# Two modulation vectors' rows moved from TensorE to VectorE inside the scan

## The chip, the cores and the metric

One Trainium2 chip; the kernel runs as one program on its 8 NeuronCores. Each core computes its own eighth of the latent positions and repeats what all cores need. Nothing is exchanged between cores. The metric is the device time of the slowest core in microseconds. Engines: PE (TensorE), DVE (VectorE), ACT (ScalarE), POOL (GpSimd), and SP, which here only issues DMAs.

## What is computed

A hybrid diffusion block in float32. Six modulation vectors of 2048 elements come from one matrix product with the conditioning vector:

```python
def modulation(cvec, w_ada, b_ada):
    m = jnp.matmul(jax.nn.silu(cvec), w_ada) + b_ada
    return jnp.split(m[..., None, :], N_MOD, axis=-1)

sh1, sc1, g1, sh2, sc2, g2 = modulation(c, ada_w[l], ada_b[l])
zl = jnp.matmul(xl * (1.0 + sc1) + sh1, w_in[l])
# three mixers on column groups of zl: gated MLP, bidirectional RWKV-7 scan, attention
mix_l = jnp.matmul(jnp.concatenate([ya_l, yb_l, yc_l], axis=-1), w_out[l])
xl = layer_norm(ALPHA * xl + g1 * mix_l, ln1_g[l], ln1_b[l])
xl = layer_norm(ALPHA * xl + g2 * sq_relu_mlp(xl * (1.0 + sc2) + sh2, w_up[l], w_down[l]),
                ln2_g[l], ln2_b[l])
```

The last two vectors, `sc2` and `g2`, are vectors 4 and 5. They are needed only after the scan. Their weights are 32 tiles ("whole rows") of 128 x 2048 float32, 1 MB each.

## The kernel before

The order of the work is written out by hand: each engine has one program, executed in order, and semaphores tie the programs together. The stages are: modulation vectors 0 and 1 and the input projection; attention (with vectors 2 and 3 computed meanwhile); the gated MLP; the features of six head pairs; **the scan**, a loop `for j in range(BPAIRS)` over these six pairs; the output projection together with the last links of the chain; and the MLP, which streams 128 MB of `w_up` and `w_down` per core.

In iteration j of the scan, PE, ACT and DVE walk through `FIRST_STAGE`, 18 steps n = 0 to 17 (inv, vt, gk, rr, gv, invT, at). Behind steps 1 to 10 stand the ten links of the sequential `chain` of the pair before: c1 to c3, then o0 to o6; the last ends in `own` on DVE (a TENSOR_REDUCE). After the 18 steps come three groups zz, w, bk (DVE copies each bk bank out of PSUM into `stack_bk`), then one ACT copy ("second heads") that needs all five bk copies, then three groups tr, nk (DVE reads each), and last rc, which DVE adds to `RH`; then `gated` finishes the pair before. Products rotate over PSUM banks 0 to 5, the chain has bank 6, the modulation rows have bank 7.

The whole rows are used in pairs 1 to 4, eight per pair. SP loads row i into slot i % 8 of `rring2` by `whole_row`. In SP's order the eight loads of pair j stand behind `load_vectors(j + 1)`, whose last load needs ("rc", j - 1) to have been added by DVE: they are issued when pair j - 1 has ended. PE takes them in `row_piece`: four products of 32 x 512 each, accumulated over four rows. After every fourth row ACT copies the bank to `row_turning`, PE turns it (`quarter_turned`), DVE adds the bias (`quarter_added`). In pair 1 the first load waits for all stored features of the stage before (`features_stored`), because its slots overlap them. The first row is wanted by PE after step n = 6 (`ROW_AFTER`).

At the end, SP loads 13 pieces of `w_out` when all rows have been used; the rest of the weight stream waits for the end of pair 5, for slots, and for two gate vectors that ACT writes to DRAM element by element.

Of the kernel before, what the change touches and what calls it, by code (L numbers as in the profile page):

```python
# [28 lines left out]
P = 128  # L29
# [37 lines left out]
ROW_AFTER, ROWS_TURNED_AFTER = (6, 9, 12, 14), 17  # L67
# [96 lines left out]
def product_ends():  # L164
# [4 lines left out]
    for n in range(ROWS_WHOLE // 4):  # L169
        ends["mr", n] = (3, 4 * n + 3)  # L170
# [10 lines left out]
def bank_uses():  # L181
# [54 lines left out]
    def rows(n):  # L236
        add(("mr", n), 7, "s")
        add(("mt", n), 7, "v")

    for j in range(BPAIRS):  # L240
# [5 lines left out]
        if 1 <= j <= ROWS_WHOLE // 8:  # L246
            rows(2 * j - 2)
# [54 lines left out]
def build_block(nc, ada, adarows, adaquarters, wst, wq, wvu, wrg, w_out, w_up, w_down, tokens, xtok, small_both, small_first, small_par, small_taps,  # L302
                small_cmask, small_amix, small_masks, small_lncol, bias, lnrows, loraw, lorab, out):
    with ExitStack() as es:
# [134 lines left out]
        row_turning = raw2[RING2][:, 0:512]  # L439
# [51 lines left out]
        def there(eng, key):  # L491
            if key in ENDS:
                stream, n = ENDS[key]
                eng.wait_ge({1: used1, 2: used2, 3: R["rows"]}[stream], n + 1)
            else:
                eng.wait_ge(filled[USES[key][0]], USES[key][1])
# [99 lines left out]
        def whole_row(eng, i):  # L596

            if i >= RINGW:
                eng.wait_ge(R["rows"], i - RINGW + 1)
            eng.dma_start(rring2[i % RINGW], adaquarters[i]).then_inc(rowld2[i % RINGW], 16)  # L600

        @block.sync
        def _(sp):
# [126 lines left out]
            def piece2(n):  # L730
# [4 lines left out]
                elif slot == RING2:  # L735
                    there(sp, ("mt", ROWS_WHOLE // 4 - 1))
# [11 lines left out]
            for j in range(1, BPAIRS):  # L748
# [14 lines left out]
                else:  # L763
# [3 lines left out]
                    sp.wait_ge(R["rows"], ROWS_WHOLE)  # L767
# [71 lines left out]
        def _(pe):  # L839
# [67 lines left out]
            def modulation_sum(c):  # L907

                key = ("ms", c)
                pe.wait_ge(used_dve, 2 * KT * (c - 1))  # L910
                bank = fill(key)
                for k in range(KT):
                    for h, hs in enumerate(heads):
                        at = P * k + HD * h
                        mm = pe.matmul(bank[hs, k:k + 1], racc[:, at:at + HD], one_col, start=True, stop=True)
# [157 lines left out]
            def row_piece(i):  # L1073

                pe.wait_ge(rowld2[i % RINGW], 16 * (i // RINGW) + 16)
                key, part = ("mr", i // 4), i % 4
                bank = fill(key) if part == 0 else banks[USES[key][0]]
                for u in range(4):
                    mm = pe.matmul(bank[32 * u:32 * u + 32, :], csil32[:, 4 * part + u, :], rring2[i % RINGW][:, 512 * u:512 * u + 512],  # L1079
                                   start=part == 0, stop=part == 3)  # L1080
                mm.then_inc(R["rows"], 1)

            def quarter_turned(n):

                key = ("mt", n)
                bank = fill(key)
                for x in range(4):
                    mm = pe.matmul(bank[:, 2 * x:2 * x + 2], row_turning[:, P * x:P * x + P], partial_sum, start=True, stop=True)
                mm.then_inc(full(key), 1)

# [142 lines left out]
            for j in range(BPAIRS):  # L1233
                rows = 8 * j - 8 if 1 <= j <= ROWS_WHOLE // 8 else None
                for n, ((name, g), _) in enumerate(FIRST_STAGE):
# [42 lines left out]
                if rows is not None:  # L1278
                    quarter_turned(rows // 4 + 1)
# [73 lines left out]
        def _(act):  # L1353
# [202 lines left out]
            def quarter_summed(n):  # L1556

                if n:
                    there(act, ("mt", n - 1))
                take(("mr", n), row_turning)  # L1560

            for j in range(BPAIRS):
                with_rows = 1 <= j <= ROWS_WHOLE // 8
                for n, ((name, g), reader) in enumerate(FIRST_STAGE):
                    if reader == "s" and (j or n >= EARLY):
                        take_first(j, name, g)
                    if with_rows and n + 1 == ROWS_TURNED_AFTER:
                        quarter_summed(2 * j - 2)
# [26 lines left out]
                if with_rows:  # L1595
                    quarter_summed(2 * j - 1)
# [7 lines left out]
            ready(act, ("ms", 2), ("mt", ROWS_WHOLE // 4 - 1))  # L1604
# [29 lines left out]
        def _(dve):  # L1634
# [380 lines left out]
            def quarter_added(n):  # L2015

                key, (c, q) = ("mt", n), divmod(n, 4)
                at = KT * (4 + c) + 4 * q
                V.tensor_tensor(modv[:, 4 + c, 4 * q:4 * q + 4, 0], use(dve, key)[:, 0:8].rearrange("p (k s) -> p k s", s=2)[:, :, 0],
                                adab_s[:, at:at + 4], ALU.add).then_inc(copy_done(key), 1)  # L2020

            for j in range(BPAIRS):
                with_rows = 1 <= j <= ROWS_WHOLE // 8
# [5 lines left out]
                if with_rows:  # L2029
                    quarter_added(2 * j - 2)  # L2030
                for g in range(3):
                    for f in TURNED_BEFORE[g]:
                        key, last_one = ("bk", j, f), instances_turned(f)[-1]
                        cols = slice(2 * T * 4 * f, 2 * T * (last_one + 1))
                        V.tensor_copy(stack_bk[:, cols], use(dve, key)[:, 0:cols.stop - cols.start]).then_inc(copy_done(key), 1)
                    if j and g == 1:
                        centred(j - 1)
# [212 lines left out]
```

## Time and profile before

| | |
|---|---|
| median of 2 runs | 1648.03 us (1646.71 to 1649.35) |
| profiled execution | 1646.32 us, of which 1644.5 us are the slowest core's span |
| spans of the 8 cores | 1614.8 to 1644.5 us |
| core 1: PE / DVE / ACT / POOL busy | 77% / 40% / 18% / 22% of the span |
| mean granted TensorE clock, core 1 | 0.906 |
| HBM traffic | 218 GB/s over the span |

All times in the text are on core 1, counted from the start of its span. The shares are averages over stages with different limits; the scan runs from about 900 to 1197 us.

### The profile page before, as it was taken

How to read it: one execution, taken by the hardware profiler on the slowest of the kernel's cores; microseconds unless marked ns; L12 is line 12 of the kernel's file. 1: busy time of each engine (PE TensorE's matmuls, PEld its weight loads, DVE VectorE, ACT ScalarE, POOL GpSimd, SP SyncE). 2: the span in 40 equal slices, each digit the busy share in tenths (PEclk: the TensorE clock that was granted, in tenths of full speed). 3: DMA queues.
4: the chain of work that ended last, by engine and by line, in shares of the span. 5: the costliest groups of instructions: out<-in, count | busy, mean ns of one | idle time of the engine just before them, and what ended most of it. 6: DMA issues, size and time to landing. Idle time of an engine off the chain costs nothing.

```text
span 1644.5 us, 25408 instructions; the slowest of 8 cores (1614.8 to 1644.5 us)
## 1 busy us (share of the span) xinstructions
PE 1268.0 (77%) x10925; PEld 863.9 (53%) x10925; DVE 656.9 (40%) x1062; ACT 292.3 (18%) x533; POOL 369.7 (22%) x436
## 2 busy tenths in 40 slices
PE   3578899999889998898835398888587666666665
PEld 0246788998489887787525276667432111111111
DVE  0115665664663678877944133444132000000001
ACT  0114311113610331232112033222200000000000
POOL 1100233440041047866966600000000000000000
PEclk9679999999989999999858599998788999899999
DMA  9985866665812234323235366786759999999996
GB/s 300 323 289 219 294 217 223 233 217 171 281 49 64 57 120 131 122 68 108 80 100 171 120 230 235 277 282 206 170 112 339 338 339 339 335 341 340 340 343 253
DMA packets 110863, 360.65 MB, mean 219 GB/s; under 512 B 47180, under 2 KB 50776, under 8 KB 84128
## 3 DMA queue, kind: packets, MB, share of 16 engines
q1 hardware_dynamic: 89608, 300.08, 56.0%
q10 hardware_dynamic: 21144, 58.95, 10.9%
q8 instruction: 87, 1.43, 0.4%
q14 instruction: 24, 0.20, 0.0%
HBM read 336.92 MB, written 22.07 MB: 218 GB/s over the span
## 4 chain that ended last, share of the span: by engine, by line
PE 36%; DMA 36%; POOL 15%; issue 6%; DVE 5%; ACT 1%; SPq 1%; ACTq 0%; DVEq 0%; POOLq 0%
DMA buf<-w_up 14%; DMA buf<-w_down 10%; POOL buf L835 8%; POOL buf L834 7%; DMA buf<-ada 6%; PE bank L863 5%; PE bank L864 5%; PE bank L865 5%; PE bank L1053 3%; DMA buf<-diagonal_blocks 2%; PE bank L1216 2%; PE bank L1079 2%; PE bank L950 1%; PE bank L1070 1%; DMA turned_inverse_blocks<-buf 1%
## 5 line engine op out<-in xcount | busy, mean ns | idle before, releaser
L1216 PE MATMUL bank<-buf 128*64 128x512 f32 x1152 | 286.2, 623 | 130.2 <-DMA buf<-w_down 66.0
L863 PE MATMUL bank<-buf 128*128 128x330 f32 (+1 forms) x832 | 300.9, 362 | 4.4 <-DVE buf L1805 2.7
L864 PE MATMUL bank<-buf 128*128 128x330 f32 (+1 forms) x832 | 292.1, 351 | 0.0
L865 PE MATMUL bank<-buf 128*128 128x330 f32 (+1 forms) x832 | 291.4, 350 | 0.0
L1216 PEld LDWEIGHTS bank<-buf 128*64 128x64 f32 x1152 | 73.4, 140 | 327.6 <-DMA buf<-w_down 117.6
L863 PEld LDWEIGHTS bank<-buf 128*128 128x128 f32 x832 | 162.5, 195 | 26.6 <-issue 10.9
L864 PEld LDWEIGHTS bank<-buf 128*128 128x128 f32 x832 | 163.0, 196 | 9.0
L865 PEld LDWEIGHTS bank<-buf 128*128 128x128 f32 x832 | 162.4, 195 | 9.3
L2071 DVE TENSOR_TENSOR buf<-bank,buf 128x512 f32<-128x512 f32 x4 | 2.8, 692 | 392.0 <-PE bank L1216 391.9
L812 POOL CAST buf<-buf 128x1024 fp32r<-128x1024 f32 x30 | 39.2, 1307 | 387.0 <-DMA buf<-wst 387.0
L835 POOL TENSOR_TENSOR buf<-buf 68x30 f32<-68x30 f32 (+9 forms) x180 | 121.6, 676 | 14.1
L834 POOL TENSOR_TENSOR buf<-buf 68x30 f32<-68x30 f32 (+9 forms) x180 | 115.2, 640 | 14.1
L1053 PE MATMUL bank<-buf 64*64 64x64 f32 x2328 | 89.4, 232 | 28.2 <-DVE buf L1922 13.6
L1703 DVE TENSOR_TENSOR buf<-buf 128x1024 fp32r<-128x1024 f32 (+2 forms) x70 | 79.3, 1151 | 78.1 <-ACT buf L1365 77.7
L1053 PEld LDWEIGHTS bank<-buf 64*64 64x64 f32 x2328 | 81.6, 146 | 46.2 <-issue 23.3
L1691 DVE SCALAR_TENSOR_TENSOR buf<-buf 128x1024 f32<-128x1024 f32 x60 | 94.2, 1609 | 26.5 <-DMA buf<-adarows 26.4
L1358 ACT COPY buf<-bank 128x384 f32<-128x384 f32 (+3 forms) x106 | 47.7, 465 | 284.0 <-PE bank L1053 80.8
L950 PE MATMUL bank<-buf 128*32 128x512 f32 x256 | 49.3, 861 | 57.8 <-DMA buf<-ada 57.8
L814 POOL TENSOR_TENSOR buf<-buf 128x1024 fp32r<-128x1024 f32 x30 | 79.8, 2661 | 2.4
L1365 ACT CAST buf<-buf 128x1024 fp32r<-128x1024 f32 (+2 forms) x70 | 66.7, 974 | 33.7 <-DMA buf<-wvu 10.3
L1619 ACT ACTIVATE buf<-bank 128x512 f32<-128x512 f32 x8 | 4.8, 597 | 300.6 <-PE bank L1216 300.6
L1079 PE MATMUL bank<-buf 128*32 128x512 f32 x256 | 34.1, 617 | 27.0 <-DMA buf<-adaquarters 27.0
(236 smaller groups left out, 1404.4 us busy)
## 6 DMA issues: line engine op xcount, KB each, us to landing
buf<-w_up SPq DMA_DIRECT2D x64, 1024.0 KB, 32.8
buf<-w_down SPq DMA_DIRECT2D x64, 1024.0 KB, 32.8
buf<-ada SPq DMA_DIRECT2D x32, 1024.0 KB, 10.6
buf<-adaquarters SPq DMA_DIRECT2D x32, 1024.0 KB, 16.1
buf<-adarows ACTq DMA_DIRECT2D x60, 512.0 KB, 6.0
buf<-wst SPq DMA_DIRECT2D x52, 512.0 KB, 4.5
buf<-w_out SPq DMA_DIRECT2D x16, 1024.0 KB, 18.2
scaled_keys<-buf ACTq DMA_DIRECT2D x24, 544.0 KB, 5.0
```

Source lines behind the costliest of these rows:

```text
L814: G.tensor_tensor(wl[slot], raw[slot], wh[slot].bitcast(F32), ALU.subtract).then_inc(split_p, 1)
L834: step(G.tensor_tensor(part, a[:, k + 1:, k:k + 1].to_broadcast(shape), a[:, k:k + 1, 0:k].to_broadcast(shape), ALU.mult))
L835: step(G.tensor_tensor(a[:, k + 1:, 0:k], a[:, k + 1:, 0:k], part, ALU.add))
L863: pe.matmul(dst, wh[slot][:, c], high, start=k == 0, stop=False)
L864: pe.matmul(dst, wh[slot][:, c], rest, start=False, stop=False)
L865: mm = pe.matmul(dst, wl[slot][:, c], high, start=False, stop=k == KT - 1)
L1053: mm = pe.matmul(bank[hs, T * n:T * n + T], lhs[hs, left(i)], rhs[hs, right(i)], start=True, stop=True)
L1079: mm = pe.matmul(bank[32 * u:32 * u + 32, :], csil32[:, 4 * part + u, :], rring2[i % RINGW][:, 512 * u:512 * u + 512], start=part == 0, st ...
L1216: mm = pe.matmul(dst[hs, :], lhs, piece[:, columns(b, h)], start=first, stop=last_one)
L1365: S_.copy(wh[slot][:, w], raw[slot][:, w]).then_inc(high_a, 1)
L1691: ins = V.scalar_tensor_tensor(part, rring[i % RINGR], csil[:, k, 0:1], part, ALU.mult, ALU.add)
L1703: V.tensor_tensor(wl[slot][:, w], raw[slot][:, w], wh[slot][:, w].bitcast(F32), ALU.subtract).then_inc(split_v, 1)
```

## The change

DVE multiplies each half row (128 x 1024) by the silu value of each partition and adds it to an accumulator `racc2` (the slot that `row_turning` was part of). That is 64 instructions, 16 in each of pairs 1 to 4. PE then only sums over the partitions, with 32 products of one column per vector (`modulation_sum`, until now used for vectors 2 and 3), at the end of pairs 2 and 4. The 32 `row_piece` and 8 `quarter_turned` of PE are gone, and so are the 8 copies of ACT and the 8 additions of DVE. The rows' layout in DRAM changes with it, not their size or the order of loads on SP.

```diff
-ROW_AFTER, ROWS_TURNED_AFTER = (6, 9, 12, 14), 17
+HALF_AFTER = (0, 11, 12, 13, 14, 15, 16, 17)
+SUMMED_AT = {2: 4, 4: 5}
...
             if i >= RINGW:
-                eng.wait_ge(R["rows"], i - RINGW + 1)
-            eng.dma_start(rring2[i % RINGW], adaquarters[i]).then_inc(rowld2[i % RINGW], 16)
+                eng.wait_ge(R["rows"], 2 * (i - RINGW) + 2)
+            eng.dma_start(rring2[i % RINGW], adalater[i]).then_inc(rowld2[i % RINGW], 16)
...
-                    if rows is not None and n in ROW_AFTER:
-                        row_piece(rows + ROW_AFTER.index(n))
-                    if rows is not None and n == ROWS_TURNED_AFTER:
-                        quarter_turned(rows // 4)
...
-                    if rows is not None:
-                        for i in ((4,), (5,), (6, 7))[g]:
-                            row_piece(rows + i)
...
-                if rows is not None:
-                    quarter_turned(rows // 4 + 1)
+                if j in SUMMED_AT:
+                    modulation_sum(SUMMED_AT[j])
...
+            def half_added(s):
+                i, h = divmod(s, 2)
+                c, k = divmod(i, KT)
+                part, row = (a[:, PIECE * h:PIECE * h + PIECE] for a in (racc2, rring2[i % RINGW]))
+                dve.wait_ge(rowld2[i % RINGW], 16 * (i // RINGW) + 16)
+                if k == 0:
+                    if c:
+                        there(dve, ("ms", 4))
+                    ins = V.tensor_scalar(part, row, csil[:, k, 0:1], None, ALU.mult)
+                else:
+                    dve.wait_ge(R["rows"], s - 1)
+                    ins = V.scalar_tensor_tensor(part, row, csil[:, k, 0:1], part, ALU.mult, ALU.add)
+                ins.then_inc(R["rows"], 1)
...
+                halves_left = iter(range(16 * j - 16, 16 * j) if 1 <= j <= ROWS_WHOLE // 8 else ())
...
+                    if n in HALF_AFTER:
+                        for s in halves_left:
+                            half_added(s)
+                            break
```

The same three lines follow every copy of a bk bank and every nk. Before `rc`, DVE has `modulation_columns(SUMMED_AT[j])` in pairs 2 and 4.

**DVE at the start of pair 2.** L1973 (L1932 in the changed kernel) reads the first links of the chain; L2013 (L1972) ends `gated`. Before:

```order
L2048 TENSOR_TENSOR buf<-bank,buf 128x128 [waits bank_5_filled]
L2009 RECIPROCAL buf<-buf 128x64 [waits scan_late,bank_6_copied_by_scalar]
L2010 TENSOR_TENSOR buf<-buf 128x64 [waits scan_steps]
L2011 TENSOR_SCALAR buf<-buf 128x64 [waits scan_steps]
L2012 TENSOR_TENSOR buf<-buf 128x64 [waits scan_steps]
L2013 TENSOR_TENSOR buf<-buf 128x64 [waits scan_steps]
L1973 SCALAR_TENSOR_TENSOR buf<-bank,buf 128x64 [waits bank_4_copied_by_vector,bank_6_filled,bank_2_copied_by_vector,bank_0_copied_by_vector]
```

The changed kernel at the same place:

```order
L2023 TENSOR_TENSOR buf<-bank,buf 128x128 [waits bank_5_filled]
L1968 RECIPROCAL buf<-buf 128x64 [waits scan_late,bank_6_copied_by_scalar]
L1969 TENSOR_TENSOR buf<-buf 128x64 [waits scan_steps]
L1970 TENSOR_SCALAR buf<-buf 128x64 [waits scan_steps]
L1971 TENSOR_TENSOR buf<-buf 128x64 [waits scan_steps]
L1972 TENSOR_TENSOR buf<-buf 128x64 [waits scan_steps]
L1986 SCALAR_TENSOR_TENSOR buf<-buf 128x1024 [waits scan_rows,whole_rows_slot_0_loaded]
L1932 SCALAR_TENSOR_TENSOR buf<-bank,buf 128x64 [waits bank_4_copied_by_vector,bank_6_filled,bank_2_copied_by_vector,bank_0_copied_by_vector]
```

A half row, with a wait on the pair's first load, now stands between `gated` and the first link of the chain.

**DVE in the later part of pair 2**, from invT over the bk copies to the first group of tr and nk. Before:

```order
L1883 COPY buf<-bank 32x5x32 [waits bank_2_filled] x2
L2019 TENSOR_TENSOR buf<-bank,buf 128x4 [waits bank_7_filled]
L2035 COPY buf<-bank 128x512 [waits bank_2_filled]
L2035 COPY buf<-bank 128x512 [waits bank_5_filled]
L2035 COPY buf<-bank 128x512 [waits bank_0_filled]
L2002 SCALAR_TENSOR_TENSOR buf<-bank,buf 128x64 [waits bank_6_filled]
L2035 COPY buf<-bank 128x512 [waits bank_3_filled]
L2035 COPY buf<-bank 128x128 [waits bank_4_filled]
L2040 TENSOR_TENSOR buf<-bank,buf 128x384 [waits bank_5_filled]
L2043 TENSOR_TENSOR buf<-bank,buf 128x384 [waits bank_0_filled]
```

The changed kernel (L2004 is the bk copy, L1986 the half row, L2012 and L2015 are tr and nk):

```order
L1842 COPY buf<-bank 32x5x32 [waits bank_2_filled] x2
L1986 SCALAR_TENSOR_TENSOR buf<-buf 128x1024 [waits scan_rows,whole_rows_slot_2_loaded] x2
L1986 SCALAR_TENSOR_TENSOR buf<-buf 128x1024 [waits scan_rows,whole_rows_slot_3_loaded] x2
L2004 COPY buf<-bank 128x512 [waits bank_2_filled]
L1986 SCALAR_TENSOR_TENSOR buf<-buf 128x1024 [waits scan_rows,whole_rows_slot_4_loaded]
L2004 COPY buf<-bank 128x512 [waits bank_5_filled]
L1986 SCALAR_TENSOR_TENSOR buf<-buf 128x1024 [waits scan_rows,whole_rows_slot_4_loaded]
L2004 COPY buf<-bank 128x512 [waits bank_0_filled]
L1986 SCALAR_TENSOR_TENSOR buf<-buf 128x1024 [waits scan_rows,whole_rows_slot_5_loaded]
L1961 SCALAR_TENSOR_TENSOR buf<-bank,buf 128x64 [waits bank_6_filled]
L2004 COPY buf<-bank 128x512 [waits bank_3_filled]
L1986 SCALAR_TENSOR_TENSOR buf<-buf 128x1024 [waits scan_rows,whole_rows_slot_5_loaded]
```

Four halves stand ahead of the first bk copy and one behind each; three more (not shown) stand behind invT's copies and the end of the chain, and one behind each nk.

**PE at the end of pair 2.** Before, L1276 is the last nk, L1284 rc:

```order
L1276 MATMUL bank<-buf 64x64 x9
L1088 MATMUL bank<-buf 128x2 [waits bank_7_copied_by_scalar]
L1088 MATMUL bank<-buf 128x2 x3
L1284 MATMUL bank<-buf 64x64 [waits bank_5_copied_by_vector,bank_2_copied_by_vector]
L1284 MATMUL bank<-buf 64x64 x3
```

The changed kernel (L1246 is the last nk, L1254 rc):

```order
L1246 MATMUL bank<-buf 64x64 x9
L911 MATMUL bank<-buf 64x1 [waits bank_7_copied_by_vector,scan_rows]
L911 MATMUL bank<-buf 64x1 x31
L1254 MATMUL bank<-buf 64x64 [waits bank_5_copied_by_vector,bank_2_copied_by_vector]
L1254 MATMUL bank<-buf 64x64 x3
```

The sum over partitions waits for the pair's last half row (`scan_rows`) and stands ahead of rc.

## Rows read from the trace of the kernel before

**Rows 1.** Busy time of each engine in scan pairs 2 and 5.

```profile
core 1: us, PE busy (x) PEld busy (x) DVE busy (x) ACT busy (x) POOL busy (x), PEclk, DMA share, GB/s
982.70:1031.10 48.40, 43.03 (x913) 33.61 (x912) 20.33 (x56) 14.48 (x33) 0.00 (x0) 0.93 0.73 245
...
1129.90:1181.00 51.10, 37.95 (x803) 34.55 (x802) 18.28 (x51) 13.40 (x31) 0.00 (x0) 0.80 0.83 257
```

**Rows 2.** Order of time, SP's queue: start us, us, what was issued.

```profile
936.98 5.65 SPq L600 DMA_DIRECT2D buf<-adaquarters  x8
...
977.49 1.28 SPq L672 DMA_DIRECT2D buf<-scaled_keys  x3
...
983.16 6.06 SPq L600 DMA_DIRECT2D buf<-adaquarters  x8
...
1124.71 13.73 SPq L746 DMA_DIRECT2D buf<-w_out  x13
```

**Rows 3.** The whole rows' first loads, issue to landing: pair 1, then pair 3.

```profile
DMA to landing us min/median/max: 6.3/6.3/6.3
...
DMA to landing us min/median/max: 8.7/8.7/8.7
```

**Rows 4.** DVE in order of time: end of pair 1, pair 2, end of pair 4.

```profile
977.10 0.56 DVE L2040 TENSOR_TENSOR buf<-bank,buf 128x384 f32<-128x384 f32 x1 [2.52 <-PE bank L1269]
...
982.48 0.29 DVE L2048 TENSOR_TENSOR buf<-bank,buf 128x128 f32<-128x128 f32 x1 [0.23 <-PE bank L1284]
...
984.89 0.48 DVE L1973 SCALAR_TENSOR_TENSOR buf<-bank,buf 128x64 f32<-128x64 f32 x2
...
1002.63 1.03 DVE L1998 TENSOR_REDUCE buf<-buf 128x64 f32<-128x512 f32 x1
...
1022.16 0.89 DVE L2035 COPY buf<-bank 128x512 f32<-128x512 f32 x2 [2.87 <-PE bank L1070]
...
1129.63 0.29 DVE L2048 TENSOR_TENSOR buf<-bank,buf 128x128 f32<-128x128 f32 x1 [0.23 <-PE bank L1284]
```

**Rows 5.** PE in order of time: pair 1's first row, its tr, then pair 2.

```profile
943.37 1.93 PE L1079 MATMUL bank<-buf 128*32 128x512 f32 x8 [27.01 <-DMA buf<-adaquarters]
...
976.15 0.92 PE L1269 MATMUL bank<-buf 64*64 64x64 f32 x24 [0.43 <-ACT buf L1594]
...
987.07 0.69 PE L1178 MATMUL bank<-buf 64*64 64x64 f32 x8
...
994.70 1.06 PE L1079 MATMUL bank<-buf 128*32 128x512 f32 x8
...
1009.10 1.05 PE L1088 MATMUL bank<-buf 128*128 128x2 f32 x8 [0.47 <-ACT buf L1358]
```

**Rows 6.** What the attention stage shows of half rows and of one partition sum.

```profile
L1691 DVE SCALAR_TENSOR_TENSOR buf<-buf x60: 1270/1284/3426, 191.2 to 374.5; 128x1024 f32<-128x1024 f32 x60
...
L1688 DVE TENSOR_SCALAR buf<-buf x4: 742/748/2978, 188.5 to 285.7; 128x1024 f32<-128x1024 f32 x4
...
277.07 2.03 PE L915 MATMUL bank<-buf 128*64 128x1 f32 x64
```

**Rows 7.** Busy time by stretch: two of pair 2, their two counterparts in pair 5.

```profile
985.40:1003.70 18.30, 15.69 (x350) 12.23 (x350) 9.53 (x28) 2.63 (x6) 0.00 (x0) 0.84 1.00 345
1003.70:1023.10 19.40, 17.16 (x346) 12.92 (x342) 5.18 (x13) 9.22 (x22) 0.00 (x0) 1.00 0.50 180
...
1132.80:1150.00 17.20, 12.40 (x246) 11.42 (x245) 9.46 (x27) 2.21 (x5) 0.00 (x0) 0.75 0.98 332
1150.00:1171.10 21.10, 16.76 (x378) 15.45 (x378) 5.15 (x12) 9.14 (x22) 0.00 (x0) 0.84 0.75 292
```

**Rows 8.** After the scan: ACT's gate stores, SP's queue, the chain that ended last.

```profile
1197.30 1.32 ACTq L1602 DMA_DIRECT2D gate_rows<-buf  x2
...
1221.70 23.93 SPq L743 DMA_DIRECT2D buf<-w_up  x13
...
1227.31 33.53 DMA buf<-w_up
```

More of the change, by code:

```diff
@@ L168, in product_ends @@
         ends[key] = (1, PLACE[kind, g, 7])
-    for n in range(ROWS_WHOLE // 4):
-        ends["mr", n] = (3, 4 * n + 3)
     ends["wo", 1] = (2, KT - 1)
@@ L299, with build_block @@
 TAPS = 2 * NCK + 1
-def build_block(nc, ada, adarows, adaquarters, wst, wq, wvu, wrg, w_out, w_up, w_down, tokens, xtok, small_both, small_first, small_par, small_taps,
+def build_block(nc, ada, adarows, adalater, wst, wq, wvu, wrg, w_out, w_up, w_down, tokens, xtok, small_both, small_first, small_par, small_taps,
                 small_cmask, small_amix, small_masks, small_lncol, bias, lnrows, loraw, lorab, out):
@@ L493, in there @@
                 stream, n = ENDS[key]
-                eng.wait_ge({1: used1, 2: used2, 3: R["rows"]}[stream], n + 1)
+                eng.wait_ge({1: used1, 2: used2}[stream], n + 1)
             else:
@@ L735, in piece2 @@
                 elif slot == RING2:
-                    there(sp, ("mt", ROWS_WHOLE // 4 - 1))
+                    there(sp, ("ms", 5))
                 elif RING2 < slot < RING2 + FREED_EARLY:
@@ L766, in _ @@
                     ready(sp, ("rr", last - 1, 0))
-                    sp.wait_ge(R["rows"], ROWS_WHOLE)
+                    sp.wait_ge(R["rows"], 2 * ROWS_WHOLE)
                     for n in range(RING2 + 1):
@@ L907, in modulation_sum @@
             def modulation_sum(c):
-                key = ("ms", c)
-                pe.wait_ge(used_dve, 2 * KT * (c - 1))
+                key, sums = ("ms", c), racc if c < 4 else racc2
+                if c < 4:
+                    pe.wait_ge(used_dve, 2 * KT * (c - 1))
+                else:
+                    pe.wait_ge(R["rows"], 2 * KT * (c - 3))
                 bank = fill(key)
@@ L914, in modulation_sum @@
                         at = P * k + HD * h
-                        mm = pe.matmul(bank[hs, k:k + 1], racc[:, at:at + HD], one_col, start=True, stop=True)
+                        mm = pe.matmul(bank[hs, k:k + 1], sums[:, at:at + HD], one_col, start=True, stop=True)
                 mm.then_inc(full(key), 1)
@@ L1071, in keys_turned @@
                 mm.then_inc(full(key), 1)
[L1073 to L1089, printed above, removed]
             def first_product(j, name, g):
@@ L2035, in _ @@
                         V.tensor_copy(stack_bk[:, cols], use(dve, key)[:, 0:cols.stop - cols.start]).then_inc(copy_done(key), 1)
+                        for s in halves_left:
+                            half_added(s)
+                            break
                     if j and g == 1:
@@ L2044, in _ @@
                                     pp[:, j, a:b, None].to_broadcast([P, b - a, T]), ALU.mult).then_inc(copy_done(key), 1)
-                if with_rows:
-                    quarter_added(2 * j - 1)
+                    for s in halves_left:
+                        half_added(s)
+                        break
+                if j in SUMMED_AT:
+                    modulation_columns(SUMMED_AT[j])
                 key = ("rc", j)
@@ L2186 @@
         adarows=vectors[2:4].reshape(2 * KT, P, D),
-        adaquarters=vectors[4:6].reshape(2, 4, 4, P, 4, 512).transpose(0, 4, 1, 3, 2, 5).reshape(2 * KT, P, D),
+        adalater=vectors[4:6].reshape(2 * KT, P, D),
         wst=tiles(w_in)[order].reshape(2 * NTILES, P, PIECE),
```

34 lines of the change are left out of this document (6 added, 28 removed).

## The prediction

> **What bounds the kernel now.** First the page's slices: from 1240 us to the end the DMA share is 1.0, so that last stage runs at the speed of the weight stream. The question is when this stream starts. The chain that ended last goes back from it to the scan: the stream's first bulk of `w_up` is issued at 1221.70 and PE waits 33.53 us for it from 1227.31; ahead of it stand the gate stores, which ACT issues at 1197.30, right behind pair 5 [rows 8]. So a microsecond in the scan is a microsecond at the end, one to one.
>
> Next, what bounds the scan. By busy time in pair 2 it is PE, 43 of 48.4 us, DVE only 20.3; pairs 3 and 4 read alike [rows 1]. That picture invites a gain. But it is a share, and the second look, at the order of time, shows that PE and DVE hand work to each other all along the chain. Pair 5 has no rows at all, and yet its counterpart stretches took 17.20 and 21.10 us against 18.30 and 19.40 in pair 2 [rows 7]. PE free of rows did not make that pair short. So I cost the change by the path, not by busy time.
>
> Marks of one pair (pair 2): rc is added until 982.77; the first link c1 is done at 985.37; `own` ends at 1003.66; the last bk copy ends at 1023.05 [rows 4]. Between bk and rc I use pair 1: tr starts at 976.15, rc is done 982.77, 6.6 us [rows 4, 5]. From rc of pair 1 (982.77) to rc of pair 4 (1129.92) are 147.15 us, 49.05 us a pair.
>
> **What goes.** PE loses eight row pieces of about 1.0 us (1.06 as the row shows, pipelined) and two turns of 1.05 us per pair: 10 us of PE a pair, 40 us in all [rows 5]. ACT loses two copies a pair; its 14.5 us of 49 never bound, so that is nothing.
>
> **What comes.** Sixteen half rows a pair. In the attention stage the same instruction has a median of 1.284 us, in 60 of them; the upper end, 3.4 us, falls where POOL works too, and POOL is idle in the scan [rows 1, 6]. So 16 x 1.28 = 20.5 us of DVE a pair on top of 20.3: 41 of 49 us. Two of the 64 that matter here (the first half of vector 4 and of vector 5) are TENSOR_SCALARs of 0.75 us.
>
> The Trainium skill (VectorE: DVE Perf Modes, "Mode 1× (REGULAR) — the baseline") gives one result per cycle at 0.96 GHz for such an operation, an estimate of 1.07 us for 1024 columns. The row has 1.28 us. By the page's figure the time would come out some 9 us lower (11 halves on the path x 0.21 x 4); the trace has a duration, so it decides.
>
> **Step 1, the start of a pair.** The first half row stands ahead of c1 on DVE and waits for a load that SP issues only after rc: 983.16, that is 0.39 us after 982.77 [rows 2, 4]. It lands 6.3 us (pair 1) to 8.7 us (pair 3) later [rows 3]. I take 6.4: in pair 1 no vectors were ahead of it in the queues, and in the changed kernel the vectors (issued at 977.49, 5.3 us before rc) go out relatively earlier since the stretch behind them grows (steps 3 and 4). Then 1.28 for the half, 0.2 for two handoffs, 0.48 for c1. So c1 is done 0.39 + 6.4 + 1.28 + 0.2 + 0.48 = 8.7 us after rc instead of 2.6. Queued behind the waiting half are the whole chain on DVE, and on PE c2, which needs c1's copy, and everything behind c2. **+6.1 us.**
>
> **Step 2, c1 to own.** Before 18.3 us [rows 7]. The two row pieces in it that lie on the path go (2.0). PE reached c2 only at 987.07, 1.7 us after c1; now inv is long done and c2 follows at once (1.5). So 14.8; with some waits on instructions taken up by the pause, 13.7. Pair 5 measures it from the other side: 17.2 us without rows, less 1.5 for c2 and some 1.2 for such a wait, 14.5. I take 14.4. **-3.9 us.**
>
> **Step 3, own to the last bk copy.** Before 19.4 us, of which DVE is busy 5.18 [rows 7]. Eleven halves stand in it now: 11 x 1.28 + 5.18 = 19.3, with about 0.05 us between instructions 20.2. PE would need less, 17.16 minus four row pieces and one turn, about 12, so DVE is the bound and PE waits. **+0.8 us.** The wait for the second heads (1.5 us) stays.
>
> **Step 4, tr to rc.** PE delivers tr and nk in some 0.9 us each [rows 5]; DVE now needs 0.56 for tr [rows 4], as much for nk, and 1.28 for a half in each group, 2.4 against PE's 1.7. Start to rc: 0.95 + 3 x 2.4 + 0.3 for rc, with 0.3 of gaps, = 8.8 against 6.6. **+2.2 us.**
>
> A pair is then 8.7 + 14.4 + 20.2 + 1.5 + 8.8 = 53.6 us. Against pair 2 alone that is the +5.2 of the four steps; against the mean of three pairs, 49.05, it is +4.5. I take the mean, three times (pairs 2 to 4), less 0.5 for pair 3's short first half: **+13**. The bounds of a pair come from the same rows: with 13.7 in step 2 it is 52.9, with a landing of 8.7 and pair 5's 17.2 and 21.1 it is 59.6.
>
> **Step 5, the partition sum**, pairs 2 and 4: PE starts it only when the last half is done; 2.03 us on PE [rows 6] and an estimated 0.4 for DVE's addition and the handoffs, and all of it ahead of rc: +2.4 each, **+4.8**. (At half clock the same instructions would cost some 1.5 us more.)
>
> **Step 6, pair 1.** Its first load waits for the features and is issued at 936.98; PE had by then gone on to n = 6 and had the row at 943.37 [rows 2, 5]. Now DVE stops at n = 0: the chain from c1 onward starts behind the landing. 943.3 + 0.1 + 0.75 + 0.1 + 0.48 = 944.7; + 14.4 + 20.2 + 1.5 + 8.8 = 989.6 for rc, before 982.77: **+6.8**.
>
> Pair 5 has no rows. The `w_out` pieces wait for the last half: before they were issued at 1124.71, 5.2 us ahead of rc, now at rc [rows 2, 4]. They are 13.6 MB, some 41 us at the 332 GB/s that these stretches reach at best [rows 7], and are first used when pair 5 is over, some 67 us after rc [rows 8], so the delay is covered, with 25 us left. I put pair 5 at 0, with 4 us either way.
>
> Sum: 13 + 4.8 + 6.8 = 24.6 us. On the profiled execution's 1646.3 us this gives 1671; its time is 1.7 us below the median of the runs shown, so **1672 us**, 1.5% slower.
>
> **Rivals.**
>
> *The clock falls too.* PE at its two levels, 1.2 and 2.4 GHz: in pair 2 the granted clock was 0.93 on average, in pair 5, without the dense row products, 0.80 [rows 1]; its stretches ran at 0.75 and 0.84 [rows 7]. If pairs 1 to 4 take pair 5's full times there, that is 17.2 - 14.4 = 2.8 and 21.1 - 20.2 = 0.9 us more each, with the sum at half clock (1.5 twice) 4 x 3.7 + 3 = 18 us: **1690 us**. For it speaks pair 5; against it, that DVE is the bound in step 3, where slower PE hides. The Trainium skill (TensorE: Matmul & The Clock Gate, "HAM oscillation — how this bites in real kernels") says that a PE which waits for data between short bursts falls back to half rate and starts each burst cold. The trace agrees at one place: the pause at c2 in pair 2 sits in a stretch of clock 0.84.
>
> *A gain, the other side.* The halves fit DVE's idle time and PE's 10 us a pair are on the path. DVE waited 28 of 48 us in pair 2 [rows 1]. Then 4 x 10 us less 2.4 twice: about **1613 us**. Against it stands step 1: it decides at the point where the first load lands later than 2.1 us after rc, and no load landed in under 6.3 us. If only that wait were absent, steps 2 to 4 would give -0.9 a pair and step 5 still +4.8: some **1649**, no change.
>
> *The waits shift on other cores.* The slowest core's pair 5 loses time to traffic of its neighbour in some executions; where the cores draw closer together or apart, some 10 us may come or go. That widens my range, not its middle: **1660 to 1684**.
>
> *The change does something else than it says.* All rows are still loaded once, in the same order; I see no room for it.
>
> **How the numbers follow.** Forecast (1660 to 1681): 0.58. Clock or contention on top (over 1681): 0.27. Step 1 smaller than I think, near no change (1630 to 1660): 0.09. The gain: 0.06. The range leaves out the gain and the outer ends: 1657 to 1690. Beyond 2%, about what a measurement of this kernel can tell from no change, are 1615 and 1681: faster 0.05, same 0.66, slower 0.29.
>
> **What would show it.** In the changed profile DVE's first half row of pairs 2 to 4 starts 6 to 9 us after rc, released by the DMA, with PE idle before its second chain link; in pair 1 that link comes at about 945. `own` to last bk copy is a nearly full DVE; pairs take about 54 us; DVE's halves have a mean of 1.28 us. I am wrong if the first load lands early, if halves cost 1.6 us or more beside DMA traffic, or if pairs shrink below 49 us.

## The result, and the profile after

The changed kernel takes **1669.78 us** in the median of 11 runs (1668.53 to 1692.62), the kernel before 1650.67 us in 10 runs (1646.71 to 1668.8) beside it. The ratio is 1.0124, with a 95% interval of 1.0086 to 1.0161: 1.2% slower, some 20 us. The interval leaves out no change, though the loss is less than the 2% from which the forecast would call it slower. The forecast was 1672 us, 24 us above the kernel before. Medians are over all executions and ratios over the fast ones alone (those in which no die ran long at a lowered clock), so that the median lies high where many were slow (e6, e8), and the marks of e5 are those of cores 0 to 3 alone. The profiled execution took 1675.66 us. Its slowest core is now core 0; before it was core 1.

From the page of the changed kernel: span, busy times, four of the slices' lines, and the chain by engine.

```profile
span 1673.9 us, 25123 instructions; the slowest of 8 cores (1638.6 to 1673.9 us)
PE 1251.8 (75%) x10733; PEld 872.8 (52%) x10733; DVE 730.1 (44%) x1120; ACT 288.1 (17%) x525; POOL 371.4 (22%) x436
PE   3778698999799998889535267767778666666664
DVE  0133665664743877898832277657323000000001
PEclk9878999999989999999657677777888999999999
DMA  9986876665711234331236556663859999999996
DMA 36%; PE 33%; POOL 13%; DVE 8%; issue 6%; SPq 2%; ACT 2%; another core or an unknown queue 1%; ACTq 0%; DVEq 0%; POOLq 0%
```

DVE went from 40% to 44% of the span. That says nothing about time: it is a share of the whole span. Where the time sits is told by the chain of work that ended last. Here it is on core 0, from 930 to 1170 us, with start, length and what was waited for.

```profile
940.17 6.42 DMA buf<-adalater
...
993.61 7.62 DMA buf<-adalater
...
1050.59 2.03 PE bank L911 x64
1053.74 6.78 DMA buf<-adalater
...
1107.20 6.86 DMA buf<-adalater
...
1162.41 3.58 PE bank L911 x64
```

Six pieces, and they are two of the new costs: four loads of a pair's first row, 27.7 us together, which SP issues as rc is done (in pair 1 when the features are stored), and two sums over the partitions. The third is the half rows themselves, which hold 10.3% of this window's chain, some 25 us. In before, such a load took 6.3 to 8.7 us from issue to landing too [rows 3], but in pairs 2 to 4 nobody waited for it. Now DVE stops for it. These are DVE's rows at the start of pairs 2 and 3 (start, length, instruction, and in brackets the idle time ahead of it and who ended it).

```profile
994.58 0.23 DVE L1972 TENSOR_TENSOR buf<-buf 128x64 f32<-128x64 f32 x1
1001.25 1.28 DVE L1986 SCALAR_TENSOR_TENSOR buf<-buf 128x1024 f32<-128x1024 f32 x1 [6.44 <-DMA buf<-adalater]
1002.45 0.47 DVE L1932 SCALAR_TENSOR_TENSOR buf<-bank,buf 128x64 f32<-128x64 f32 x2
...
1060.54 0.75 DVE L1983 TENSOR_SCALAR buf<-buf 128x1024 f32<-128x1024 f32 x1 [4.95 <-DMA buf<-adalater]
1061.21 0.47 DVE L1932 SCALAR_TENSOR_TENSOR buf<-bank,buf 128x64 f32<-128x64 f32 x2
```

L1932 is c1, the first link of the chain. In before it followed the small instructions ahead of it without a pause (984.89 in [rows 4]); now a half row stands between, and this half waits 6.44 and 4.95 us. The half rows themselves cost what the attention stage showed [rows 6]:

```profile
L1986 DVE SCALAR_TENSOR_TENSOR buf<-buf x60: 1273/1277/1287, 965.3 to 1161.1; 128x1024 f32<-128x1024 f32 x60
  DMA buf<-adalater: 12.1, 2
```

Minimum, median and maximum are within 1.1%. The Trainium skill (VectorE: DVE Perf Modes, "The TRN2 errata — SBUF-src ops pay a fixed extra latency per instruction") counts a fixed term per instruction on top of a column per cycle and gives (N+151)/0.96 for an f32 tensor_tensor; an estimate from it for 1024 columns is 1.22 us. The trace has 1.277, so it agrees within 5%.

The busy time of each engine in stretches of core 0 (columns: stretch, its length, busy us and instructions by engine, granted clock, DMA share, GB/s). In order: start of pair 2, pair 2 from `own` to the last bk copy, start of pair 3, pair 3 from `own`, pair 4 from the last bk copy to rc with the sum.

```profile
993.20:1002.90 9.70, 0.83 (x26) 0.66 (x20) 3.12 (x9) 0.41 (x2) 0.00 (x0) 0.59 0.73 223
1020.40:1040.20 19.80, 14.51 (x299) 13.53 (x299) 18.36 (x25) 8.72 (x21) 0.00 (x0) 0.83 0.21 54
1053.30:1062.30 9.00, 5.23 (x87) 4.83 (x88) 2.72 (x9) 1.25 (x4) 0.00 (x0) 0.50 0.74 242
1075.80:1096.10 20.30, 14.84 (x325) 13.71 (x324) 17.78 (x24) 8.71 (x21) 0.00 (x0) 0.83 0.40 127
1151.00:1167.00 16.00, 12.17 (x210) 11.39 (x210) 8.21 (x13) 1.10 (x1) 0.00 (x0) 0.64 0.14 49
```

PE is busy 0.83 of 9.70 us at the start of pair 2. From `own` on, DVE is busy 18.36 of 19.80 us, as the forecast had it. But PE's clock is 0.83 there, where the same stretch before showed 1.00 on core 1 [rows 7]. One pair of one core overstates the fall: over the eight cores and pairs 2 to 4 the median granted clock is 0.92 before (0.78 to 1.00) and 0.83 after (0.77 to 0.91) from `own` to the last bk copy, and 1.00 before and 0.84 after from there to rc. And the sum at the end of pair 4 of core 0 meets half clock:

```profile
1152.60 1.55 PE L1239 MATMUL bank<-buf 64*64 64x64 f32 x24 [4.20 <-ACT buf L1555]
...
1162.41 3.58 PE L911 MATMUL bank<-buf 128*64 128x1 f32 x64 [2.23 <-DVE buf L1986]
```

The same sum took 2.03 us in the attention stage [rows 6]. The granted clock was at the lower level, 1.2 GHz, from 1152 us on, behind the pause of 4.20 us that a wait for ACT's copies left; it was full again from 1159 us, and fell once more at 1162.3 us, behind the 2.23 us in which PE waited for the last half row. This is not the usual case: of the sixteen sums in the scan (eight cores, pairs 2 and 4) ten took 2.03 us, two some 2.6 and four 3.58 us.

The lower clock from `own` on is seen in single products too. TensorE by line and shape in that stretch of pair 2, first after (core 0), then before (core 1), with count, busy us and mean ns:

```profile
L1049 PE MATMUL bank<-buf 64*64 64x64 f32 x136 | 5.4, 244 | 0.0
L1057 PE MATMUL bank<-buf 64*64 64x64 f32 x68 | 3.9, 313 | 0.0
```

```profile
L1053 PE MATMUL bank<-buf 64*64 64x64 f32 x136 | 4.6, 220 | 0.0
L1079 PE MATMUL bank<-buf 128*32 128x512 f32 x32 | 4.3, 605 | 0.0
L1061 PE MATMUL bank<-buf 64*64 64x64 f32 x68 | 2.5, 220 | 1.4 <-issue 1.4
```

The same 204 products take 9.3 us instead of 7.1 (in the median over the cores 8.9 instead of 7.1): of the 4.3 us that the 512-column row products took with them, some 2 came back.

One core can mislead, so the table takes the marks of each core from its order of time, and the median over the eight cores (for the four steps also over pairs 2 to 4). The last column is the whole scan to the end of pair 4: from the issue of the first whole rows to rc of pair 4.

| us | rc to c1 | c1 to `own` | `own` to last bk | bk to rc | pair 1 (issue to rc) | pairs 2, 3, 4, 5 | issue to rc 4 |
|---|---|---|---|---|---|---|---|
| before | 2.5 | 16.9 | 21.1 | 8.2 | 44.8 | 48.8, 48.8, 49.0, 54.7 | 191.9 |
| after | 8.2 | 14.7 | 19.6 | 13.1 | 51.6 | 57.8, 52.5, 57.7, 49.7 | 218.6 |

### The profile page after: what moved, and what is told of

Same layout as the page of the kernel before. It is cut to its first block, busy times and chain, and to the rows that moved or that the text cites. A ratio compares the mean times of both kernels' runs of the same rounds, so it can differ in the third digit from the quotient of the medians.

```text
span 1673.9 us, 25123 instructions; the slowest of 8 cores (1638.6 to 1673.9 us)
## 1 busy us (share of the span) xinstructions
PE 1251.8 (75%) x10733; PEld 872.8 (52%) x10733; DVE 730.1 (44%) x1120; ACT 288.1 (17%) x525; POOL 371.4 (22%) x436
## 4 chain that ended last, share of the span: by engine, by line
DMA 36%; PE 33%; POOL 13%; DVE 8%; issue 6%; SPq 2%; ACT 2%; another core or an unknown queue 1%; ACTq 0%; DVEq 0%; POOLq 0%
DMA buf<-w_up 12%; DMA buf<-w_down 10%; POOL buf L828 7%; POOL buf L827 6%; DMA buf<-ada 6%; PE bank L856 5%; PE bank L857 5%; PE bank L858 5%; PE bank L1194 4%; PE bank L1049 2%; DMA buf<-diagonal_blocks 2%; DMA buf<-adalater 2%; DMA buf<-adarows 2%; DVE buf L1986 1%; PE bank L1057 1%
## 5 line engine op out<-in xcount | busy, mean ns | idle before, releaser
L828 POOL TENSOR_TENSOR buf<-buf 68x30 f32<-68x30 f32 (+9 forms) x180 | 124.8, 693 | 14.1
L827 POOL TENSOR_TENSOR buf<-buf 68x30 f32<-68x30 f32 (+9 forms) x180 | 114.4, 636 | 14.1
L1650 DVE SCALAR_TENSOR_TENSOR buf<-buf 128x1024 f32<-128x1024 f32 x60 | 96.2, 1642 | 30.4 <-DMA buf<-adarows 30.3
L1049 PEld LDWEIGHTS bank<-buf 64*64 64x64 f32 x2328 | 85.0, 151 | 31.9 <-DVE buf L1881 14.9
L1328 ACT COPY buf<-bank 128x384 f32<-128x384 f32 (+1 forms) x98 | 43.6, 455 | 318.3 <-PE bank L1057 124.6
L946 PE MATMUL bank<-buf 128*32 128x512 f32 x256 | 50.4, 875 | 49.1 <-DMA buf<-ada 49.1
L1986 DVE SCALAR_TENSOR_TENSOR buf<-buf 128x1024 f32<-128x1024 f32 x60 | 75.7, 1278 | 12.5 <-DMA buf<-adalater 12.1
L1335 ACT CAST buf<-buf 128x1024 fp32r<-128x1024 f32 (+2 forms) x70 | 66.7, 974 | 31.2 <-DMA buf<-wvu 10.8
```

Of the source, the lines that this page charges most:

```text
L827: step(G.tensor_tensor(part, a[:, k + 1:, k:k + 1].to_broadcast(shape), a[:, k:k + 1, 0:k].to_broadcast(shape), ALU.mult))
L828: step(G.tensor_tensor(a[:, k + 1:, 0:k], a[:, k + 1:, 0:k], part, ALU.add))
L1049: mm = pe.matmul(bank[hs, T * n:T * n + T], lhs[hs, left(i)], rhs[hs, right(i)], start=True, stop=True)
L1335: S_.copy(wh[slot][:, w], raw[slot][:, w]).then_inc(high_a, 1)
L1650: ins = V.scalar_tensor_tensor(part, rring[i % RINGR], csil[:, k, 0:1], part, ALU.mult, ALU.add)
L1986: ins = V.scalar_tensor_tensor(part, row, csil[:, k, 0:1], part, ALU.mult, ALU.add)
```

## The experiments

All but one start from the changed kernel. Ratios are to the kernel before, run on the same chip (its median was 1655.14 us for e1 to e4, 1656.94 us for e5 to e8).

**e1: no half row ahead of c1.** The first half now stands behind step 11, and two stand behind step 17; the number of halves stays.

```diff
-HALF_AFTER = (0, 11, 12, 13, 14, 15, 16, 17)
+HALF_AFTER = (11, 12, 13, 14, 15, 16, 17, 17)
...
-                    if n in HALF_AFTER:
+                    for _ in range(HALF_AFTER.count(n)):
```

> The changed kernel, but no half row stands ahead of the chain: the one behind step 0 goes behind step 17, where two stand then. Theory (the first half row's wait for its load is what costs most): c1 is done 2.6 us after rc instead of 8.3 to 9, some 3.8 us of that come back as the waits that the pause had covered, so pairs 2 to 4 lose about 3 us each; in pair 1 the chain no longer waits for the first landing, rc comes about 14 us earlier. Sum: some 24 us less than the changed kernel, 1646 us, level with the kernel before. Rival (DVE's work in the handoffs and the lower clock cost it, wherever the first half stands): 5 us less at most.

Measured: 1643.89 us, ratio 0.9959 (0.9925 to 0.9993). DVE at the start of pair 4, core 1:

```profile
1087.63 0.28 DVE L2023 TENSOR_TENSOR buf<-bank,buf 128x128 f32<-128x128 f32 x1
...
1089.27 0.22 DVE L1972 TENSOR_TENSOR buf<-buf 128x64 f32<-128x64 f32 x1
1089.45 0.47 DVE L1932 SCALAR_TENSOR_TENSOR buf<-bank,buf 128x64 f32<-128x64 f32 x2
```

rc at 1087.63, c1 behind it with no pause: 2.0 us instead of 8.2 (in pairs 3 and 5, behind a sum, it is 4.2). The scan to rc 4 is 192.0 us, 26.6 less than after, and the ratio fell by 0.0165, some 27 us. So this one move is worth more than the whole loss. But it does not bring each pair back to where it was. Pairs 2 to 4 take 53.9, 49.9 and 50.6 us, 7.8 us more than before together; pair 1 takes 36.8 us, 8.0 less than before. There the chain runs to its end without a row. In before PE stood for 27.01 us ahead of the first row behind step 6 (943.37 in [rows 5]), in the middle of the chain; here `own` is done first, and only then does DVE wait (core 1, pair 1):

```profile
930.54 1.04 DVE L1957 TENSOR_REDUCE buf<-buf 128x64 f32<-128x512 f32 x1
950.53 0.75 DVE L1983 TENSOR_SCALAR buf<-buf 128x1024 f32<-128x1024 f32 x1 [18.94 <-DMA buf<-adalater]
```

Of the 26.6 us, 14.8 are pair 1's.

**e2: the sum behind the variance.** PE's partition sum and DVE's addition of its columns move behind rc, with all halves where they were.

```diff
-                if j in SUMMED_AT:
-                    modulation_sum(SUMMED_AT[j])
...
+                if j in SUMMED_AT:
+                    modulation_sum(SUMMED_AT[j])
```

> The changed kernel, but the sum over partitions of vector 4 stands on PE behind rc and the variance of pair 2, in the pause that the next pair's first half makes, and that of vector 5 behind the variance of pair 4; DVE's addition follows behind gated. Theory (the sum on the path costs 4.3 us a time, half of it because PE has paused and runs at half clock): pair 2 shortens by 4 us (the sum hides in pair 3's pause), pair 4 by 4 us, of which pair 5 gives 2 to 3.5 back, since nothing hides the sum there. Some 5 to 6 us less than the changed kernel: 1664 us. Rival (pairs 2 and 4 are long for another reason, such as waits on instructions): no difference in them.

Measured: 1668.51 us, ratio 1.0075 (1.0040 to 1.0109), so 0.5% below after, some 8 us; the intervals overlap. In the trace the effect is plain: bk to rc is 10.7 us in place of 13.1, and pairs 2 and 4 are 52.9 and 52.6 us in place of 57.8 and 57.7. That is 5 us a sum, against 2.4 in the forecast, though only 2.5 (pair 2) and 3.3 us (pair 4) of it lie between the last bk copy and rc. Part comes back in pair 5 (53.2 us, +3.5).

**e3: narrow halves.** All halves but the first two of each vector (60 of 64) take 16 columns. All waits and loads stay. This kernel leaves out most of the sums of vectors 4 and 5.

```diff
-                part, row = (a[:, PIECE * h:PIECE * h + PIECE] for a in (racc2, rring2[i % RINGW]))
+                width = PIECE if k == 0 else 16
+                part, row = (a[:, PIECE * h:PIECE * h + width] for a in (racc2, rring2[i % RINGW]))
```

> The changed kernel with 60 of the 64 half rows narrowed to 16 columns (vectors 4 and 5 are then not summed fully; the first tile's halves stay whole). All loads, waits and places stay, DVE's work of 60 x 1.28 us goes. Theory (own to the last bk copy is DVE's own work): the stretch falls from 20.2 to the 16 us or so that PE needs, c1 comes 1.2 us sooner, tr to rc falls from 9 to 6.7 us: a pair takes 46 us instead of 53.5, in all 30 us less than the changed kernel, 1640 us. Rival (PE with a lowered clock or waits on instructions is the bound without rows as well, as in pair 5): own to the last bk copy stays at 20 to 21 us and the time falls by 10 us or less.

Measured: 1662.58 us, ratio 1.0048 (1.0005 to 1.0091), some 13 us below after. The theory that DVE is the bound from `own` on falls with it. Core 1, that stretch in pairs 2 and 3:

```profile
1019.10:1037.40 18.30, 14.33 (x303) 13.24 (x299) 6.99 (x25) 8.71 (x21) 0.00 (x0) 0.78 0.30 85
1073.00:1091.60 18.60, 15.13 (x325) 14.14 (x324) 7.43 (x24) 8.71 (x21) 0.00 (x0) 0.82 0.29 89
```

DVE is busy 7 us instead of 18, and the stretch still takes 18.7 us in the median instead of 19.6. So eleven halves cost 0.9 us there. PE, its pauses and the handoffs alone need almost the same time.

**e4: the wait alone.** The kernel before, with one memset of a spare column on DVE ahead of c1, which waits for the same load.

```diff
+                    if n == 0 and with_rows:
+                        dve.wait_ge(rowld2[0], 16 * j)
+                        V.memset(mtmp[:, T:T + 1], 0.0)
```

> The kernel before, with one addition: in pairs 1 to 4 DVE clears one spare column behind step 0, ahead of the chain, after a wait for the pair's first row. PE still does all the rows. This is the wait of the changed kernel by itself. Theory: c1 is done about 7.3 us after rc instead of 2.6, 1.5 to 2.5 us of it are swallowed: pairs 2 to 4 lengthen by 2 to 3 us each, pair 1 by about 7 us, 14 to 16 us in all, 1665 us. Rival (the wait hides behind PE's row work and its own waits): under 4 us.

Measured: 1669.95 us, ratio 1.0065 (1.0027 to 1.0103). Core 1, pair 2:

```profile
1001.77 0.06 DVE L2029 MEMSET buf<- 128x1 f32 x1 [6.86 <-DMA buf<-adaquarters]
1001.91 0.48 DVE L1973 SCALAR_TENSOR_TENSOR buf<-bank,buf 128x64 f32<-128x64 f32 x2
```

An instruction of 0.06 us opens the pause: c1 is done 8.2 us after rc in the median, pairs go from 48.8 to 54.3 us, and the scan to rc 4 is 23.9 us longer. At the end only some 11 us show.

**e5: the floor.** e7 below with e3's narrow halves: hardly any row work is left on either engine. Its vectors 4 and 5 are as incomplete as e3's.

> No half row ahead of the chain, the sums behind rc and variance, and 60 of 64 half rows narrowed to 16 columns (vectors 4 and 5 not fully summed; loads and waits stay). So neither PE nor DVE has the row work: what remains is what the rest of the scan costs by itself. If PE's 40 us of row work had been on the path, a pair takes 39 us and the time is about 1610. The reading of the runs so far (without the dense products PE's clock falls, and the chain of PE, ACT and DVE keeps 14 us from c1 to own and 18.5 us from own to the last bk copy): 2 + 15 + 18.5 + 7.8 = 43 to 46 us a pair, 1620 to 1632 us.

Measured: 1644.10 us, ratio 0.9891 (0.9853 to 0.9929). Against before, which has the row work on PE, hardly any of it is worth 1.1%, 18 us; against e7, which has it on DVE, the ratio is 0.5% lower, some 9 us, with overlapping intervals. From `own` to the last bk copy e5 takes 19.1 us, with neither rows on PE nor halves on DVE. Core 0, pair 2:

```profile
1004.70:1023.20 18.50, 14.58 (x299) 13.51 (x299) 7.10 (x25) 8.70 (x21) 0.00 (x0) 0.82 0.84 304
```

**e6: dense products back.** e7 with 32 groups of four 496-column products into a free bank, where PE had its row pieces; their result is not used.

```diff
+            def dense_products(count):
+                for _ in range(count):
+                    for u in range(4):
+                        pe.matmul(banks[7][32 * u:32 * u + 32, 16:], csil32[:, u, :], csil32.rearrange("p k s -> p (k s)")[:, 16:],
+                                  start=True, stop=True)
```

> As both_moves (no half row ahead of the chain, sums behind rc and variance, full half rows on DVE), and PE again has 32 idle groups of four dense products, 496 columns from a constant tile into unused columns of bank 7, at the places where the row pieces stood; nobody reads them. Reading: the dense products hold the clock, so the granted clock from own to the last bk copy is 1.00 again instead of 0.83, the rest of PE's work is faster, and the 32 us of added PE work cost less than a third of themselves: up to 10 us above both_moves. Rival (PE's work is simply added, the clock does not follow it): 25 to 32 us above both_moves.

Measured: 1660.52 us, ratio 0.9975 (0.9931 to 1.0019), 0.3% above e7 with overlapping intervals. From `own` on, in pairs 2 and 4 of core 0, e6 and then e7:

```profile
989.80:1013.60 23.80, 19.29 (x425) 13.48 (x419) 19.58 (x26) 9.23 (x22) 0.00 (x0) 1.00 0.70 220
1095.20:1118.90 23.70, 20.38 (x414) 13.65 (x413) 19.69 (x26) 8.81 (x21) 0.00 (x0) 0.93 0.56 172
```

```profile
991.60:1011.20 19.60, 14.04 (x307) 12.91 (x302) 19.37 (x26) 8.71 (x21) 0.00 (x0) 0.81 0.62 222
1094.40:1114.10 19.70, 14.44 (x304) 13.27 (x300) 19.47 (x26) 8.71 (x21) 0.00 (x0) 0.82 0.50 169
```

With the dense products the clock is back at 1.00 and 0.93, without them 0.81 and 0.82 (medians over the cores and pairs 2 to 4: 0.92 and 0.83). They add 5.3 and 5.9 us of busy PE and here 4 us of time; over the cores the stretch is 21.8 against 19.8 us, and bk to rc is 9.4 against 10.9. The whole scan to rc 4 is 3.6 us longer (191.6 against 188.0) for 32 groups. So dense products of the kind that the change took off PE keep its clock up. In e4, which has the pause of after but the rows on PE, the clock of the same stretch is 0.92 as well: it is the dense work that it follows, not the pause ahead of the chain. The clock is not all that made the products cheap. They keep PE busy for some 8 to 9 us a pair; its other work is 3.3 to 4.5 us shorter than in e7, a pair is 0.7 to 1.9 us longer, and the rest, 2 to 5 us, filled pauses that PE has in any case.

**e7: both moves.** e1's and e2's edits together.

> The changed kernel with the two moves together: no half row ahead of the chain, and both sums over partitions behind rc and variance. If the two effects add: 24 to 27 us from the first, some 3 us more from the second (the sum now delays the next pair's chain, which has no pause to hide it): 1640 us, 0.7 to 1% faster than the kernel before. Rival (the second move only shifts the sum's 4 us into the next pair): level with the first move alone, 1644 us.

Measured: 1647.29 us in 12 runs, ratio 0.9945 (0.9909 to 0.9981). It beats both kernels, if by little; from e1 it is not told apart. Most of e2's gain is gone once the wait is gone: pair 3 takes 53.4 us here and 49.9 in e1. The moved sum then stands ahead of the next pair's c1, which is done 4.9 to 6.5 us after rc (4.2 in e1), and c1 to `own` takes 16.7 us (14.2 in e1); in e2 the sum lay beside the wait for the load.

**e8: first row early.** SP issues the first row of pairs 2 to 4 behind that pair's block loads, ahead of its wait for rc; the half stays ahead of c1.

```diff
+                if 1 < j < last:
+                    whole_row(sp, 8 * j - 8)
...
-                    for i in range(8 * j - 8, 8 * j):
+                    for i in range(8 * j - 8 + (j > 1), 8 * j):
```

> The changed kernel; on SP the load of each pair's first row (pairs 2 to 4) is issued before the late values, in the middle of the pair before, when its slot is free. The half row still stands ahead of the chain but its load has landed. Theory (it is the load's landing that costs, not the 1.28 us): c1 is done 4 us after rc instead of 8 to 9, the stretch behind it gives 1 to 2 back, so pairs 2 to 4 shorten by 3 us each; pair 1 stays. Some 9 us less than the changed kernel: 1661 us. Rival (DVE's work as such, or the queue behind the load): 3 us or less.

Measured: 1675.56 us, ratio 1.0082 (1.0037 to 1.0127). Start of pair 4, core 2:

```profile
1096.78 0.22 DVE L1974 TENSOR_TENSOR buf<-buf 128x64 f32<-128x64 f32 x1
1096.92 1.28 DVE L1988 SCALAR_TENSOR_TENSOR buf<-buf 128x1024 f32<-128x1024 f32 x1
1098.12 0.47 DVE L1934 SCALAR_TENSOR_TENSOR buf<-bank,buf 128x64 f32<-128x64 f32 x2
```

The half starts at once and c1 is done 3.2 us after rc, 5.0 earlier than in after; against e1's 2.0, the half row by itself costs 1.2. The scan to rc 4 is 10.4 us shorter than after, about the 9 expected: pairs 2 to 4 have 13.1 us less, pair 1 keeps its wait (53.0 us), and c1 to `own` and bk to rc stayed (14.8 and 13.1). The ratio is only 0.4% lower, with overlapping intervals, so the end of the kernel does not show this gain clear of noise; the scan does.

**All nine together.** Longer scan to rc 4 (from the medians over cores), and longer time (ratio less one, times the median of before on that chip), both against before:

| | scan to rc 4, us | time, us |
|---|---|---|
| after | +26.7 | +20.5 |
| e4 wait alone | +23.9 | +10.8 |
| e2 late sum | +19.8 | +12.4 |
| e8 first row early | +16.3 | +13.6 |
| e3 narrow halves | +13.8 | +7.9 |
| e1 no half first | +0.1 | -6.8 |
| e6 dense products | -0.3 | -4.1 |
| e7 both moves | -3.9 | -9.1 |
| e5 floor | -15.9 | -18.1 |

A straight line through the nine has slope 0.87 (0.93 without e4) and passes 5 us below zero. So a microsecond of scan does arrive as about a microsecond at the end, but most variants do some 5 us better than their scan tells. A part lies in pair 5: 54.7 us in before's profile, 49.7 to 53.8 in all but e7 (54.4). The rest may be that before's one profiled execution (1646.32 us) was quicker than its medians on these chips (1650.67 to 1656.94); that is argued, not shown. Why e4 lies 7 us below the line of the others stays open.

## Why the prediction was right, point by point

- **What bounds: right.** The end is still the weight stream; the slices' DMA share is full there. "One to one" holds as a slope, as the table shows. Between cores of one execution it doesn't: in before, cores 1, 3, 5 and 7 reach rc of pair 5 at 1195 us on average, cores 0, 2, 4 and 6 at 1163, and their spans differ by only 14.5 us. A core that comes late has its 128 MB of weights sooner (447 against 464 us from rc to the end). That the cores share the traffic, so that only a shift of all of them arrives whole, is the likely reading; no run tests it.
- **Step 1: right,** +5.6 us in the median (8.2 against 2.5) for +6.1. The loads took 6.8 to 7.6 us in pairs 2 to 4 on core 0; over the cores 5.3 to 7.7, with a median of 6.4, the figure taken. ("No load landed in under 6.3 us" holds for the core that was read; others in before have first loads of 4.8 us.) e4 shows the wait by itself, e1 its absence, e8 that it is the load's issue behind rc that costs, and the half row by itself only 1.2 us.
- **Step 2: the length right, the gain too large.** 14.7 us for 14.4 forecast. But before's median is 16.9 and not the 18.3 of the one row used, so the step gave 2.2 us and not 3.9.
- **Step 3: the length right, the reason wrong.** 19.6 us for 20.2. But "PE would need less, about 12, so DVE is the bound" failed. The number took PE's busy time of before, less the rows, at before's clock of 1.00. Without rows the clock falls to 0.83, PE is busy 14.5 us, and the stretch takes 18.7 (e3) to 19.1 us (e5) with DVE nearly free. What fills the rest is not DVE: in the median over cores and pairs PE waits 0.0 us for DVE in this stretch, but it pauses for 2.8 us (3.1 in e3) behind nothing that the profile names. Every one of the 14 such pauses over 1.5 us in the scan of before's core 1 and after's core 0 ends 1.3 to 1.6 us after a 16 KB packet of the queue that brings instructions, so they are most likely waits of PE for its own code. That DVE looks full at 18.4 of 19.8 us proves nothing: two engines were near the same length. Also before's median is 21.1, not the 19.4 of the one row used, so the step was a gain of 1.5 us and not a cost of 0.8. The errors of steps 2 and 3, 1.7 and 2.3 us a pair, cancel to 0.6: that the length of a pair came right is in part luck.
- **Step 4: right.** Pair 3, which has no sum, takes 10.7 us on core 0 from the last bk copy to rc, and 10.7 is e2's median; the forecast has 1.5 + 8.8 = 10.3.
- **Step 5: too small.** 2.4 us a sum forecast; the pairs with a sum are 5.2 and 5.3 us longer than pair 3 and 5 us longer than in e2. Between the last bk copy and rc, where the step puts it, it cost 2.5 (pair 2) and 3.4 us (pair 4) more than pair 3 has. Where the half clock holds the sum takes 3.58 us, the 1.5 more that the step named and left out, and DVE waited 3.68 us for it on core 0; but that is so in four of sixteen places. The rest lies outside that stretch (c1 to `own` takes 16.5 us in pair 2 and 14.1 in pair 3), and why it follows the sum stays open.
- **Step 6: right.** From the first issue to rc of pair 1, 51.6 us in the median and 53.2 on core 0, for 52.6.
- **Pair 5: 0 forecast, -5.0 in the medians** (54.7 to 49.7), just outside the 4 either way. In before the median lies between two groups: 59.7 to 67.0 us on cores 1, 3, 5 and 7, which come late, and 45.5 to 49.6 on the others. After the change only cores 4 and 6 have long ones (63.3 and 57.7). So this gain most likely comes from how the cores stand to each other, which the forecast could not tell. `w_out` issued at rc of pair 4 harmed nothing, as said.
- **The sum.** Pairs 2 to 4 take 168.0 us in the medians, for 56.0 + 53.1 + 56.0 = 165.1 forecast with the sums. Scan to rc 4: +26.7 for +24.6. What was too small in step 5, pair 5 gave back, and that is luck. At the end +24 was forecast and some +20 came; 1669.78 lies so close to 1672 also because the kernel before had 1650.67 beside it and not the 1648.03 that the forecast started from.
- **The rivals.** *A gain* of 35 us was out of reach: the floor e5 has 18 us for hardly any rows. But its second half, 1649 us "if only that wait were absent", was near: e1, 1643.89 us, though 8 us of that came from pair 1, where no step had looked for a gain. *The clock falls too* is half right. It did fall: 0.92 to 0.83 in the median from `own` on, and 0.50 behind the pause at the start of pair 3. It cost the sum 1.5 us in four of sixteen places and helped to make PE as long as DVE; the 18 us on top did not come. The Trainium skill (TensorE: Matmul & The Clock Gate, "HAM oscillation — how this bites in real kernels") has bursts that start cold behind waits; the trace agrees at L1239 and L911 in pair 4 and in the row of 1053.30. *The waits shift on other cores*: they did, in pair 5 as said above, and the slowest core changed from 1 to 0, inside the range given.

## What to carry to other kernels

Price moved work by what it must wait for, before its busy time: the first of a pair's sixteen half rows, which waits for a load at the head of VectorE's share of a chain, cost about what the whole change lost, and moving it by one line of a table gave as much back, 12 us in pairs 2 to 4 and 15 in pair 1. Work with no deadline belongs where its operand is long there, and behind the chain rather than within it: in pair 1 that beat the kernel before by 8 us. And taking dense products off TensorE is worth less than their busy time, since they may be what keeps its clock up, and since a part of them fills pauses.

## What the runs showed of the hardware that was not expected

- TensorE's granted clock fell from 0.92 to 0.83 (medians of eight cores and three pairs; on the core and pair shown from 1.00) when the 5.4 us of row work, 4.3 of it 512-column products, left a stretch in which it stayed busy 14.5 of 19.8 us. Thirty-two groups of four dense products brought 0.92 back and cost 3.6 us of the scan, or 0.11 us a group, where in before a row piece took about 1.0 us of PE.
- TensorE's pauses over 1.5 us that no engine or data load ends, 1.7 to 13.5 us long, each end 1.3 to 1.6 us after a 16 KB packet of the instruction queue (14 of 14 in the scan of the two cores read).
- A 1024-column f32 half row on VectorE takes 1.273 to 1.287 us, whether the DMA share beside it is 0.14 or 0.40.
- The last stage takes 444 to 467 us for the same bytes on the cores of one execution, and it is shorter on the four that reach it some 32 us later than the others.
